# Attention scores of a hybrid encoder by 64-row products of 256 columns, even and odd heads in separate PSUM banks, and a changed order of ScalarE's work in a tile

**Trace summary.** One profiled execution on the slowest core, in us unless ns is written; L12 is line 12 of the kernel. 1 busy time (PEld: TensorE's weight loads), 2 busy tenths in 40 slices (PEclk: granted clock), 3 DMA queues, 4 the chain that ended last, 5 costly groups with the idle time before them and its releaser, 6 DMA issues.

```text
span 794.3 us, 13762 instructions; the slowest of 8 cores (782.4 to 794.3 us)
## 1 busy us (share of the span) xinstructions
PE 611.0 (77%) x3781; PEld 324.4 (41%) x3781; DVE 618.6 (78%) x1191; ACT 543.2 (68%) x818; POOL 455.5 (57%) x446
## 2 busy tenths in 40 slices
PE   2574646676687799999987978888988888889574
PEld 0232223333343455455544433445554554545332
DVE  3476999999999999999987464567877678776843
ACT  3588968897887879696957462666665766656520
POOL 0234859787788767767665541454545545455461
PEclk9896776877789999999999799899999999999977
DMA  7974736566373527262514366765757666553321
GB/s 142 195 137 131 177 67 173 115 170 170 77 186 81 146 80 199 83 174 96 172 54 126 84 170 152 146 109 139 114 103 137 112 136 114 104 135 78 70 55 43
DMA packets 124483, 98.36 MB, mean 124 GB/s; under 512 B 102784, under 2 KB 104600, under 8 KB 124409
## 3 DMA queue, kind: packets, MB, share of 16 engines
q1 hardware_dynamic: 119225, 88.05, 45.9%
q0 software_dynamic: 5184, 9.44, 7.4%
HBM read 64.28 MB, written 18.19 MB: 104 GB/s over the span
## 4 chain that ended last, share of the span: by engine, by line
issue 26%; DVE 19%; PE 17%; ACT 17%; POOL 13%; DMA 6%; SPq 1%; DVEq 1%; ACTq 0%; POOLq 0%
PE PW L603 4%; DVE TI L1016 4%; POOL TI L1188 3%; POOL PTT L1146 3%; PE P L503 3%; POOL A L1178 3%; PE XP L572 2%; ACT PE L712 2%; DMA XS<-xt 2%; PE PG L586 2%; DVE SS L952 2%; DMA OGT<-OG 2%; DVE TI L1037 2%; ACT A L805 2%; DVE TMPO L931 2%
## 5 line engine op out<-in xcount | busy, mean ns | idle before, releaser
L1146 POOL TENSOR_TENSOR PTT<-PE,EAB 128x1024 bf16<-128x1024 f32 x68 | 145.4, 2139 | 136.9 <-ACT PE L712 134.5
L1016 DVE SCALAR_TENSOR_TENSOR TI<-XP,PVT,TI 128x384 f32<-128x384 f32 (+1 forms) x264 | 152.9, 597 | 25.9 <-ACT TI L775 24.0
L572 PE MATMUL XP<-XNT,WinX 128*128 128x387 bf16 (+1 forms) x704 | 154.9, 373 | 14.7 <-DMA XNT<-XNK 9.7
L712 ACT ACTIVATE PE<-PS,MNEG 128x1024 f32<-128x1024 f32 x68 | 75.1, 1105 | 87.5 <-PE PS L471 87.5
L1037 DVE TENSOR_TENSOR_SCAN TI<-LA,HC,TI 128x384 f32<-128x384 f32 (+1 forms) x88 | 103.1, 1172 | 11.9 <-POOL TI L1188 11.5
L572 PEld LDWEIGHTS XP<-XNT,WinX 128*128 128x128 bf16 x704 | 76.5, 110 | 78.8 <-issue 46.1
L1188 POOL TENSOR_TENSOR TI<-A,TI 128x384 f32<-128x384 f32 (+1 forms) x88 | 96.4, 1096 | 16.3 <-ACT A L805 16.0
L618 PE MATMUL GR<-XCb,WG 128*128 128x384 bf16 (+1 forms) x176 | 48.4, 361 | 69.4 <-POOL XCb L1163 35.6
L1178 POOL TENSOR_TENSOR A<-LA 128x384 f32<-128x384 f32 (+1 forms) x88 | 90.2, 1025 | 0.0
L1163 POOL CAST XCb<-TI 128x384 bf16<-128x384 f32 (+1 forms) x88 | 49.4, 562 | 64.7 <-DVE TI L1016 64.2
L1171 POOL TENSOR_TENSOR HG<-TI,SG 128x384 bf16<-128x384 f32 (+1 forms) x48 | 46.3, 966 | 63.6 <-DVE TI L1037 47.6
(11 more groups left out here) (155 smaller groups left out, 1156.5 us busy)
## 6 DMA issues: line engine op xcount, KB each, us to landing
XS<-xt SPq DMA_DIRECT2D x32, 512.0 KB, 4.7
x1d<-XR SPq DMA_DIRECT2D x18, 512.0 KB, 3.1
XR<-xt SPq DMA_DIRECT2D x17, 512.0 KB, 4.5
BST<-w_in_b SPq DMA_DIRECT2D x16, 512.0 KB, 5.8
XS<-x1d SPq DMA_DIRECT2D x9, 512.0 KB, 4.8
X<-x1d SPq DMA_DIRECT2D x9, 512.0 KB, 5.2
yp<-XS SPq DMA_DIRECT2D x8, 512.0 KB, 3.0
yp<-X SPq DMA_DIRECT2D x8, 512.0 KB, 2.9
```

What stands on the lines that cost most here:

```text
L572: ins = e.matmul(XP[s % NXP][:, 0:n + 3], WinX[:, c, kc, :], XNT[k % 2][:, kc, X0 - 3:X0 + n], start=(kc == 0), stop=(kc == NCH - 1))
L712: e.activation(PX[st % 2][:, :], PS[:, :], AF.Exp, bias=MNEG[:, 0:1])._wait_ge(s_sc, g + 1).then_inc(s_exp, 1)
L1016: e.scalar_tensor_tensor(TI[:, s % NTI, 0:n], XP[s % NXP][:, t:t + n], PVT[:, 8 * t + c:8 * t + c + 1], TI[:, s % NTI, 0:n], ALU.mult, ALU ...
L1146: e.tensor_tensor(PTT[st % 2][:, :].rearrange("p (b j q) -> p b j q", b=2, j=4), PX[st % 2][:, :].rearrange("p (b j q) -> p b j q", b=2, j=4),
```

**Timings so far.**

| | before |
|---|---|
| median of 3 runs | 793.76 us (792.29 to 812.82) |
| profiled execution, its own time | 795.38 us |
| its span (core 3; the eight cores 782.4 to 794.3) | 794.3 us |
| busy, whole span: PE, DVE, ACT, POOL | 77%, 78%, 68%, 57% |
| busy from 640 to 680 us: PE, DVE, ACT, POOL | 35.75, 32.06, 26.86, 21.51 us of 40 |
| granted PE clock from 640 to 680 us | 1.00 |
| `expo(0)` of two tiles that follow each other starts at | 648.30 and 664.80 us |
| from 570 to 770 us, 12 tiles: score products | x384, 128 columns each; median 219 ns of one, first in to last out |

**Task.**

```python
# layer B, after a recurrent layer A (conv, RG-LRU, SiLU gate) whose output is x
k = rms_norm((rms_norm(x, kv_norm) @ w_kv)[..., :128].reshape(B, T, 2, 64), k_norm)   # 2 kv heads
q = rms_norm((rms_norm(x, b_norm) @ w_in)[..., :1024].reshape(B, T, 16, 64), q_norm) * 64 ** -0.5
s = einsum('bnqkgd,bnskd->bnkgqs', q, k_window)      # 16 query heads, 8 of them on one kv head
s = s - slopes * dist                                # ALiBi; window of 128 keys and the own chunk of 64
p = exp(s - m) / (sum(exp(s - m)) + exp(sink - m))   # softmax with a learned sink
o = einsum('bnkgqs,bnskd->bnqkgd', p, v)
x = x + (o * silu(gate)) @ b_w_out
```

**Patch.** K is no longer padded: the same 64 features stand in both halves of the 128 rows (K2 and KD are half as wide, and the zero fill of KD is gone). A score product takes 64 rows, those of the even or the odd head, and 256 columns, two heads of one parity at once. There are 4 products for a stage in place of 8, alternating between the upper and the lower rows; even heads go to PSUM bank 0, odd heads to bank 1. EAB, PTT's reading and the decay's setup in stage A follow the new order of heads (the mask products of stage A become 8 of half the size). In ACT's list `expo(1)` now stands ahead of the square of P0, and `expo(3)` ahead of `normb`.

```diff
@@ -121,7 +121,7 @@
     SMO = sb("SMO", [128, 8])
     SS19 = sb("SS19", [128, 19]); LN19 = sb("LN19", [128, 19]); R19 = sb("R19", [128, 19])
     GAIN = sb("GAIN", [128, D])
-    EAB = sb("EAB", [128, 2, N_HEADS, 128], BF16)
+    EAB = sb("EAB", [128, 4, 2, 2, 2, 128], BF16)
     Wkv = sb("Wkv", [128, NCH, 256], BF16)
     XS = [sb("XS%d" % i, [128, D]) for i in range(3)]
     XNK = [sb("XNK%d" % i, [128, D], BF16) for i in range(3)]
@@ -163,12 +163,12 @@
     sb("PAD", [128, LWORDS - (2 * D + D + D + 512 + 4 * D)])
     SQ = sb("SQ", [128, D + 128])
     QN = sb("QN", [128, D], BF16)
-    K2 = sb("K2", [128, NAH, 2, 2, 128], BF16); VA = sb("VA", [128, NAH, 2, 65], BF16)
-    K2C = sb("K2C", [128, 2, 2, 128], BF16); VAC = sb("VAC", [128, 2, 65], BF16)
+    K2 = sb("K2", [128, NAH, 2, 128], BF16); VA = sb("VA", [128, NAH, 2, 65], BF16)
+    K2C = sb("K2C", [128, 2, 128], BF16); VAC = sb("VAC", [128, 2, 65], BF16)
     KN = sb("KN", [128, 128])
     KOUT = sb("KOUT", [128, 128]); VOUT = sb("VOUT", [128, 128])
-    KD = sb("KD", [128, 2, 2, 128], BF16)
-    sb("PADX", [128, 4 * D - (D + 128 + D // 2 + 1024 + 260 + 256 + 65 + 128 + 256 + 256)])
+    KD = sb("KD", [128, 2, 128], BF16)
+    sb("PADX", [128, 4 * D - (D + 128 + D // 2 + 512 + 260 + 128 + 65 + 128 + 256 + 128)])
     X1 = XS + [sb("X1_%d" % i, [128, D]) for i in range(3, NX1)]
     SGB = [sb("SGB%d" % i, [128, D]) for i in range(3)]
     QNT = [sb("QNT%d" % i, [128, D], BF16) for i in range(3)]
@@ -367,8 +366,7 @@
                 if g >= NAH:
                     e.wait_ge(s_sc, 4 * (g - NAH + 1))
                 e.wait_ge(s_kd, g + 1)
-                e.dma_start_transpose(out=K2[:, g % NAH].rearrange("p k r t -> p (k r) t"),
-                                      in_=KD[:, :, :, :].rearrange("p k r t -> p (k r t)")).then_inc(s_k2t[g % NAH], 16)
+                e.dma_start_transpose(out=K2[:, g % NAH], in_=KD[:, :, :].rearrange("p k t -> p (k t)")).then_inc(s_k2t[g % NAH], 16)
             if 1 <= g < NV:
                 if g >= 4:
                     e.wait_ge(s_sc, 4 * (g - 3))
@@ -465,11 +463,11 @@
                     else:
                         e.wait_ge(s_k2t[(a - 1) % NAH], 16 * ((a - 1) // NAH + 1))
                 e.wait_ge(s_exp, 4 * b + st)
-                for bank, Kt in ((0, K2p), (1, K2c)):
-                    for jj in range(4):
-                        oc, par = (h0 + jj) // 2, (h0 + jj) % 2
-                        ins = e.matmul(PS[:, bank * 512 + jj * 128:bank * 512 + (jj + 1) * 128], Kt[:, kvh, par, :],
-                                       v3(QNT[a % 3])[:, oc, :], start=True, stop=True)
+                for blk, Kt in ((0, K2p), (1, K2c)):
+                    for par in range(2):
+                        c0 = par * 512 + blk * 256
+                        ins = e.matmul(PS[:, c0:c0 + 256], Kt[64 * par:64 * par + 64, kvh, :],
+                                       v3(QNT[a % 3])[64 * par:64 * par + 64, 2 * st:2 * st + 2, :], start=True, stop=True)
                 ins.then_inc(s_sc, 1)
 
             def values(st):
@@ -480,9 +478,10 @@
                     e.wait_ge(s_va, a + 1)
                 e.wait_ge(s_den, 3 * g)
                 for jj in range(4):
-                    e.matmul(PV[:, jj * 65:(jj + 1) * 65], PTT[st % 2][:, jj * 128:(jj + 1) * 128], VAp[:, kvh, :],
+                    c0 = (jj % 2) * 512 + (jj // 2) * 128
+                    e.matmul(PV[:, jj * 65:(jj + 1) * 65], PTT[st % 2][:, c0:c0 + 128], VAp[:, kvh, :],
                              start=True, stop=False)
-                    ins = e.matmul(PV[:, jj * 65:(jj + 1) * 65], PTT[st % 2][:, 512 + jj * 128:512 + (jj + 1) * 128],
+                    ins = e.matmul(PV[:, jj * 65:(jj + 1) * 65], PTT[st % 2][:, c0 + 256:c0 + 384],
                                    VAc[:, kvh, :], start=False, stop=True)
                 ins.then_inc(s_pvm, 1)
 
@@ -666,7 +665,7 @@
 
         def decay(h):
             slope = float(2.0 ** (-8.0 * (h + 1) / N_HEADS))
-            ins = e.activation(EAB[:, :, h, :], DISTM[:, 0:256].rearrange("p (a q) -> p a q", a=2), AF.Exp, scale=-slope)
+            ins = e.activation(EAB[:, h // 4, h % 2, :, (h % 4) // 2, :], DISTM[:, 0:256].rearrange("p (a q) -> p a q", a=2), AF.Exp, scale=-slope)
             if h % 8 == 7:
                 ins.then_inc(s_eab, 1)
 
@@ -721,11 +720,11 @@
                 e.activation(S[:, :], P1[:, :], AF.Exp, scale=-1.0)._wait_ge(s_gbb, p).then_inc(s_eg, 1)
                 e.activation(S[:, :], S[:, :], AF.Ln, bias=CONSTS[:, 3:4])._wait_ge(s_eg, p).then_inc(s_lg, 1)
                 e.activation(S[:, :], S[:, :], AF.Exp, scale=-1.0)._wait_ge(s_lg, p).then_inc(s_sig, 1)
+            if att:
+                expo(1)
             if full:
                 e.wait_ge(s_ss18, f)
                 e.activation(SQ[:, 0:D], P0[:, :], AF.Square)._wait_ge(s_q, f).then_inc(s_qsq, 1)
-            if att:
-                expo(1)
             if front:
                 e.activation(SQ[:, D:D + 128], PM[:, 0:128], AF.Square)._wait_ge(s_kv, f + 1).then_inc(s_sqk, 1)
             if 1 <= f and f + 2 < NV:
@@ -742,10 +741,10 @@
                 if f >= 2:
                     e.wait_ge(s_qn, f - 1)
                 rstd(f, lo, hi)
+            if att:
+                expo(3)
             if 1 <= f and f + 2 < NV:
                 normb(f + 2)
-            if att:
-                expo(3)
 
         for s in range(NSTEP):
             k, c = divmod(s, 8)
@@ -900,9 +899,8 @@
         def prologue():
             e.wait_ge(s_x, NG)
             e.wait_ge(s_ckv, 48)
-            e.wait_ge(s_kdz, 1)
             for par in range(2):
-                ins = e.tensor_tensor(KD[:, :, par, par * 64:par * 64 + 64],
+                ins = e.tensor_tensor(KD[:, :, par * 64:par * 64 + 64],
                                       KOUT[:, :].rearrange("p (k d) -> p k d", k=2),
                                       GQ8[:, :].unsqueeze(1).to_broadcast([128, 2, HD]), ALU.mult)
             ins.then_inc(s_kdc, 1)
@@ -1132,7 +1130,6 @@
 
         def prologue():
             e.wait_ge(s_x, NG)
-            e.memset(KD[:, :, :, :].rearrange("p k r t -> p (k r t)"), 0.0).then_inc(s_kdz, 1)
             e.memset(VA[:, :, :, :].rearrange("p a k d -> p (a k d)"), 1.0)
             e.memset(VAC[:, :, HD:HD + 1], 1.0).then_inc(s_vaz, 1)
 
@@ -1143,9 +1140,8 @@
                     g = 4 * (a - 1) + st
                     if g >= 2:
                         e.wait_ge(s_pvm, g - 1)
-                    e.tensor_tensor(PTT[st % 2][:, :].rearrange("p (b j q) -> p b j q", b=2, j=4),
-                                    PX[st % 2][:, :].rearrange("p (b j q) -> p b j q", b=2, j=4),
-                                    EAB[:, :, 4 * st:4 * st + 4, :], ALU.mult)._wait_ge(s_exp, g + 1).then_inc(s_pt, 1)
+                    e.tensor_tensor(PTT[st % 2][:, :], PX[st % 2][:, :], EAB[:, st].rearrange("p r a j q -> p (r a j q)"),
+                                    ALU.mult)._wait_ge(s_exp, g + 1).then_inc(s_pt, 1)
 
         for s in range(NSTEP):
             k, c = divmod(s, 8)
@@ -1187,18 +1183,17 @@
                 e.wait_ge(s_rt, j // 4 + 1)
                 e.tensor_tensor(TI[:, j % NTI, 0:n], A2[:, j % NA2, 0:n], TI[:, j % NTI, 0:n],
                                 ALU.mult)._wait_ge(s_ti, j + 1).then_inc(s_b, 1)
-            if s in (13, 15, 17, 19):
-                g = (s - 13) // 2
-                q, h8 = divmod(g, 2)
-                e.tensor_tensor(EAB[:, q, 8 * h8:8 * h8 + 8, :], EAB[:, q, 8 * h8:8 * h8 + 8, :],
-                                DISTM[:, 256 + 128 * q:384 + 128 * q].unsqueeze(1).to_broadcast([128, 8, 128]),
-                                ALU.mult)._wait_ge(s_eab, h8 + 1).then_inc(s_eabd, 1)
+            if 13 <= s < 21:
+                st, q = divmod(s - 13, 2)
+                e.tensor_tensor(EAB[:, st, :, q, :, :], EAB[:, st, :, q, :, :],
+                                DISTM[:, 256 + 128 * q:384 + 128 * q].unsqueeze(1).unsqueeze(1).to_broadcast([128, 2, 2, 128]),
+                                ALU.mult)._wait_ge(s_eab, st // 2 + 1).then_inc(s_eabd, 1)
             piece = PIECE_AT.index(s) if s in PIECE_AT else -1
             if 0 <= piece < NCH:
                 st = piece
                 e.dma_start(out=WinG[:, st, :, :].rearrange("p c n -> p (c n)"), in_=w_in_a[8 + st]).then_inc(s_wgb[st], 16)
             if piece == NCH:
-                e.wait_ge(s_eabd, 4)
+                e.wait_ge(s_eabd, 8)
             if piece >= NCH:
                 kc = piece - NCH
                 e.dma_start(out=WoutA[:, kc, :], in_=w_out_a[kc * 128:(kc + 1) * 128, :]).then_inc(s_wouta, 16)
```

More of the change, by code:

```diff
@@ L217, in build @@
     s_cst, s_hst, s_cstd = sem("s_cst"), sem("s_hst"), sem("s_cstd")
-    s_eab, s_eabd, s_kdz, s_vaz, s_kdc = sem("s_eab"), sem("s_eabd"), sem("s_kdz"), sem("s_vaz"), sem("s_kdc")
+    s_eab, s_eabd, s_vaz, s_kdc = sem("s_eab"), sem("s_eabd"), sem("s_vaz"), sem("s_kdc")
     s_x1l = [sem("s_x1l%d" % i) for i in range(NX1)]
```

(5 more changed lines are left out.)

**Predicted.** The prediction took a ring through VectorE, TensorE and ScalarE as the bound, no engine being full. Residual addition about 0, fourth product 0.4 to 0.6 us, scores 0.2: 0.6 us a tile, 17 tiles, 10 us; 783 us, range 772 to 791.

**Effect.** Change in run time: -2.8%.

| | before | after |
|---|---|---|
| median | 794.09 us (4 runs, 792.29 to 812.82) | 772.28 us (4 runs, 770.98 to 774.54) |
| ratio, 95% interval | | 0.972, 0.967 to 0.977 |
| profiled execution, its own time | 795.38 us | 774.54 us |
| span of its slowest core | 794.3 us (core 3) | 773.5 us (core 1) |
| stage B, first exponential of the first attention tile to the end, mean of 8 cores | 296.6 us | 279.6 us |

A forecast was written before the change was run, and what follows sets the result against it.

The forecast's parts named there:

- the ring: Stage B, a tile's period: residual addition frees P1, TensorE fills it, next scores and exponential, ScalarE's gate, VectorE again; 16.50 us.
- The wait of the third scores: Stage B, TensorE waits 1.38 us for the second exponential, behind a square; 1.00 us of that goes.
- The wait of the last values: Stage B, TensorE waits 0.60 us for GpSimd's fourth product, held by the fourth exponential; that goes, giving 0.4 to 0.6 us.
- The score products: Stage B, if row halves overlap, up to half of a group's 0.61 us goes, about 0.2 us ahead of the first exponential.
- The first gating: Stage B, VectorE's gating takes 2.37 us beside GpSimd's product; it should end about 1 us earlier with that product.
- the second gating would fall into the third product: Stage B, VectorE's second gating now runs beside GpSimd's third product and holds the second residual addition; no separate size.
- the load of x1 and with it the third product stay, so the second residual addition moves by about 0: Stage B, the third exponential stands behind a square waiting 1.10 us for the load, so GpSimd's third product stays; about 0.
- The sum: Stage B, residual addition about 0, fourth product 0.4 to 0.6 us, scores 0.2 us: 0.6 us of a tile, 10 us.
- The forecast's rival: Stage B, if the load moves along with the ring, 1.4 us of a tile, 24 us, time 770 us; no chance given.
- Stage A changes by nothing that counts: Stage A, the recurrent layer: the change was claimed to alter nothing that counts there; no size given.

**Why the prediction was too small.**

The forecast was 783 us, a gain of 11 us; the kernel took 772.28 us against 794.09, a ratio of 0.972 (0.967 to 0.977). The main cause of the gain is ScalarE's new order in stage B, the work on tiles of 128 rows by layer B. Two exponentials moved ahead of other work in its list, and each move pulls a wait out of the ring of TensorE, ScalarE and VectorE that sets a tile's period. The period fell from 16.57 to 15.39 us and stage B from 296.6 to 279.6 us. With the order alone stage B was 9.6 us shorter, with the new products alone 2.4 us, with both 17.0 us; so of the 17.0 us the order is worth 9.6 us by itself and 14.6 us on top of the products.

**The wait of the third scores.** Forecast: 1.00 of 1.38 us goes when the second exponential moves ahead of the square of P0. The trace after shows 0.38 us left. Right, and right too that most of it is hidden: with this exponential alone put back, the third scores waited 1.3 us a tile and the period grew by 0.29 us, stage B by 5.1 us, the larger of the two moves.

**The wait of the last values.** Forecast: 0.4 to 0.6 us of a tile, from the fourth exponential ahead of the normalization. From the start of P1's second half to the last values product the tiles took 2.47 us before and 1.87 us after: 0.60 us, the upper end. With this exponential alone put back behind the normalization it cost 0.14 us of a tile, since the load of x1 then came earlier and the residual addition gave 0.15 us back. A wait's length inside a ring is not its price.

**The score products.** Forecast: about 0.2 us ahead of the first exponential, if products of the upper and the lower 64 rows overlap. From the first scores to that exponential it was 0.64 us and is 0.43, the same with the products alone. The columns are as many as before, so the two row halves overlap: four products of 256 columns take 0.40 us from the first start to the last end where one takes 0.27 us, while eight of 128 columns, one taking 0.22 us, took 0.61 us: 0.056 us for each that follows, so 0.11 us for 256 columns and some 0.6 us for four in a row. The Trainium skill's "TensorEngine Tiling (Array Packing)", section "Tiling Modes", has it that different tiles can run their weight loads and products in parallel; the trace agrees, 0.13 us for the three that follow the first.

**The first gating.** Forecast: VectorE's first gating ends about 1 us earlier, with GpSimd's product. It ends 7.79 us into the tile, not 8.70, and its time fell from 2.37 to 1.46 us in the tiles shown. In one tile after the change it ends 0.29 us behind the product (658.80 and 658.51 us), and a gating takes 0.42 us where no product runs. By the Trainium skill, "SBUF — State Buffer", section "Who interferes with whom", a VectorE instruction with two SBUF inputs contends with a GpSimd instruction that reads SBUF, and the pair of ports that the two engines share is an exclusive lock; the trace agrees, in these times. The forecast that the second gating would fall into the third product came true as well: it takes 1.41 us in that tile.

**The step that failed: the load of x1 and with it the third product stay, so the second residual addition moves by about 0.** The addition ends 0.31 us earlier in the tile (12.74 to 12.43 us). That the third product would come to hold it was right. After the change it ends 4.18 us behind the start of the third exponential in 39 of the 40 tiles. Before, it ended at 12.66 us in 29 of them, wherever between 7.31 and 8.43 us that exponential started: VectorE came to the second gating only at 11.64 us, and comes to it at 10.70 us now. What was mis-sized is the place of the third product. The forecast took it from one tile, and there it was late, as these rows of the kernel before show (core 3, the tile from 648.30 us on):

```profile
656.84 1.09 ACT L712 ACTIVATE PE<-PS,MNEG 128x1024 f32<-128x1024 f32 x1
...
658.01 2.13 POOL L1146 TENSOR_TENSOR PTT<-PE,EAB 128x1024 bf16<-128x1024 f32 x1 [1.29 <-ACT PE L712]
...
659.93 0.49 DVE L934 TENSOR_TENSOR OG<-TMPO,SGB 128x256 bf16<-128x256 f32 x1
...
660.35 0.67 DVE L938 TENSOR_TENSOR X<-X,P 128x512 f32<-128x512 f32 x1
```

The third exponential starts 8.54 us into this tile, and 4.18 us behind it is 12.72 us, which gives the forecast's "about 0". In the mean of the 40 tiles it started at 8.15 us; had it stayed there, the addition would end at about 12.33 us, an estimate by the same sum, 0.41 us earlier than before.

Nor did the load stay. It is issued 0.48 us later in the tile (2.49 to 2.97 us), behind the last gating of the tile before and OG's transpose, and the square that waits for it follows the issue by 4.27 us, not 4.60, so that the third exponential starts at 8.29 us. The shorter load comes of a term that the forecast left out: unpadded K halves its DMA transposes, 128x256 elements for 128x512, and they run beside this load. With two blocks of unread zeros added to K, so that its transposes were as wide as before and all else as in the changed kernel, the load took 4.56 us to the square, the third exponential started at 8.57 us, the addition ended at 12.75 us and the period was 15.68 us. That the addition then ended where it did before the change is chance: the later issue puts the third exponential of the mean tile where the forecast's one tile had it.

**The sum.** 0.6 us of a tile was forecast, 1.18 measured: 0.31 us by the residual addition, 0.60 by the last values, 0.21 by the scores and 0.05 by a shorter way from the addition to the projection (0.24 to 0.19 us; the rest is rounding). Even by its own terms, 0.4 to 0.6 and 0.2, the forecast took the lowest sum. The forecast's rival, 24 us if the load moves along with the ring, is nearer in its number only, as the load was issued later and not earlier in the tile.

**Stage A changes by nothing that counts.** Stage A, the recurrent layer, gave about 2 us. From the first scan to the 81st, mean of 8 cores, the two measured kernels with four long products of decay and mask took 371.2 and 371.3 us, and the six with eight short ones between 368.2 and 369.7 us. The scans beside the products took 1.34 us in the mean in place of 1.54. That the shorter blocks let VectorE in sooner is argued from these rows; no run changed the mask products alone.

**What stays open.** 17.0 us of stage B and 1.6 us of stage A, by the traces of the kernels before and after, make 18.6 us, at the lower end of the 18 to 26 us of the ratio's interval. The time is that of the slowest of 8 cores, and the first attention tile began between 486.0 and 498.3 us on the cores before and between 486.3 and 494.9 us after; the spread isn't fixed (core 1 of the changed kernel took between 764.3 and 773.5 us in its four runs), and its cause is open. By stage B the products seem worth 4.5 us on top of the order, with transposes as wide as before, and 2.4 us without it, from one trace of each kernel; whether that difference is real, and what makes it, is not settled. That the narrower transposes make the load shorter is shown by the run with the zeros; why a transpose beside a load slows it is open.

**What to carry to other kernels.**

In a period that is a ring, follow each wait to what it releases, and to where two lists meet again, before pricing it: here waits of 1.0 and 0.6 us came to 0.29 and 0.14 us of a tile when put back one by one. Read the place of a step from many tiles: the one tile that was read had the third exponential 0.4 us behind the mean, and this hid the gain of the residual addition. When a layout shrinks, list every transfer of that tensor and what runs beside it; half a transpose gave 0.3 us of a tile through a load that nobody had touched. Before a transfer is moved ahead in a queue, look at who waits for the one that it passes: the load issued first cost the whole gain.

**What the hardware showed beyond that.**

- Row halves overlap, but not for free. The group of four 64-row products is followed by TensorE's next work 0.33 us after its start (median of 108 groups; 0.45 us before), while the halved columns alone would give 0.45 / 2 = 0.23 us. About 0.1 us, an estimate from these, seems to go at the change between 64-row and 128-row products, where the weight load ahead of the next projection shows 0.21 us of "issue"; no run varied this alone. The Trainium skill's "TensorEngine Tiling (Array Packing)", section "Tiling Modes", says that a change of the tiling mode drains TensorE; the gap of about 0.1 us agrees with it.
- Transfers of one queue can slow each other: OG's transpose took 3.1 us to land when issued ahead of the 512 KB load of x1 and 4.3 us behind it.
